# Attention kernel: the compressed probabilities and each slot's outputs turned by transposing transfers

## The edit

The transposes of the probabilities (`c_tr`) and of a slot's outputs (`o_tr`) are taken off TensorE, and the copies behind them (`c_eT`, `o_out`) off VectorE. SyncE's queue issues transposing transfers within the chip's SBUF instead: 128x1024 bf16 for each group of probabilities, always the whole tile, and two of 128x512 for a slot's outputs. The product of the probabilities is placed 11 steps behind its transfer and not 3.5, and in the static order at least 8 units lie between them, except where a slot's chain is run to its end ahead of its selected branch. SyncE's queue now follows the same static order, with the loads of queries and masks and the stores of outputs in it. The last slot's outputs are turned in SyncE's queue too, behind the loads of the merging stage's tiles 1 and 2.

```diff
 GROUP_STEPS = ((0, "c_qk", 0), (1, "c_qk", 1), (3, "c_exp"), (5, "c_sum"), (6, "c_acc", 0), (7, "c_acc", 1),
-               (8.5, "c_tr"), (10, "c_eT"), (12, "c_pv"), (13.5, "c_on"))
+               (7.5, "c_tr"), (18.5, "c_pv"), (20, "c_on"))
+TURN_UNITS = 8
...
-        if tails and tails[0][0] <= at[0] and not bank6["chain"] and not bank6["output"] and bank6["free"] <= at[0]:
+        if tails and tails[0][0] <= at[0]:
             _, g = tails.pop(0)
-            bank6["output"] = True
             yield ("o_tr", g)
-            later(2, ("o_out", g))
+            later(TURN_UNITS, ("o_st", g))
...
     def writes6(step):
-        return step[0] in ("c_tr", "c_pn") or step[0] == "c_qk" and step[3] == 0
+        return step[0] == "c_pn" or step[0] == "c_qk" and step[3] == 0
 
     def reads6(step):
-        return step[0] in ("c_eT", "c_pno", "c_exp")
+        return step[0] in ("c_pno", "c_exp")
 
     def advance(chain, to_end=False):
         while chain["steps"]:
             t, step = chain["steps"][0]
             if not to_end and chain["from"] + t * chain["scale"] > at[0]:
                 return
+            if not to_end and (step[0] == "c_pv" and at[0] < chain["turned"] or writes6(step) and bank6["free"] > at[0]):
+                chain["from"] += 1
+                return
+            if step[0] == "c_tr":
+                chain["turned"] = at[0] + TURN_UNITS
             if writes6(step):
-                if to_end:
-                    yield from [s for _, s in due if s[0] == "o_out"]
-                    due[:] = [d for d in due if d[1][0] != "o_out"]
-                    bank6["output"] = False
-                elif bank6["output"] or bank6["free"] > at[0]:
-                    chain["from"] += 1
-                    return
                 bank6["chain"] = True
...
-    in6 = [s for s in ORDER if s[0] in ("c_tr", "c_pn", "o_tr") or s[0] == "c_qk" and s[3] == 0]
+    in6 = [s for s in ORDER if s[0] == "c_pn" or s[0] == "c_qk" and s[3] == 0]
...
         e.wait_ge(*st_q.at(7))
         e.wait_ge(*e_go.at())
-        for p, g in enumerate(SEQ):
-            if p >= 2:
-                h = SEQ[p - 2]
-                e.wait_ge(*e_qk.at((h, "slc", 2 * h + 1)))
-                load_q(e, g)
-                store_o(e, h)
-            if g >= ALL_SELECTED:
-                if ranked_earlier(g) is not None:
-                    e.wait_ge(*k_top.at((ranked_earlier(g), 1)))
-                e.dma_start(out=vma, in_=D["vmadd"][g]).then_inc(*ld_vma.up(g, 16))
-
-        store_o(e, SEQ[14])
+        load_vma(e, SEQ[0])
+        for s in ORDER[:ORDER.index(("qk", 15, "fox", 31, 31))]:
+            kind, g = s[0], s[1]
+            if kind == "qk" and s[2:4] == ("slc", 2 * g + 1) and SEQ.index(g) + 2 < 16:
+                e.wait_ge(*e_qk.at(s[1:4]))
+                load_q(e, SEQ[SEQ.index(g) + 2])
+            elif kind == "c_tr":
+                e.wait_ge(*k_bf.at(s[1:3]))
+                if s[2] == 1:
+                    e.wait_ge(*k_pv.at((g, 0)))
+                elif g != SEQ[0]:
+                    e.wait_ge(*k_pv.at((earlier(g), 1)))
+                e.dma_start_transpose(out=eT.rearrange("p r c t -> p (r c) t"), in_=ebf.rearrange("p r c -> p (r c)")).then_inc(*k_tr.up(s[1:3], 16))
+            elif kind == "c_top" and s[2] == 1 and ranked_later(g) is not None:
+                e.wait_ge(*k_top.at((g, 1)))
+                load_vma(e, ranked_later(g))
+            elif kind == "o_tr":
+                turn_outputs(e, g)
+            elif kind == "o_st":
+                store_o(e, g)
+
         e.wait_ge(*st_o[0].at(SEQ[14]))
...
         load_h(1)
 
+        for b in range(1, 3):
+            e.dma_start(out=OT[b], in_=ot_dram[b]).then_inc(*ld_o[b].up("ot", 16))
+        turn_outputs(e, 15)
         store_o(e, 15)
-        for b in range(1, 4):
-            if b == 3:
-                e.wait_ge(*st_o[1].at(15))
-            e.dma_start(out=OT[b], in_=ot_dram[b]).then_inc(*ld_o[b].up("ot", 16))
+        e.wait_ge(*st_o[1].at(15))
+        e.dma_start(out=OT[3], in_=ot_dram[3]).then_inc(*ld_o[3].up("ot", 16))
...
+    def turn_outputs(e, g):
+        e.wait_ge(*e_fin.at((g, "fox")))
+        if earlier(g, 2) is not None:
+            e.wait_ge(*st_o[buf(g)].at(earlier(g, 2)))
+        e.dma_start_transpose(out=ost[buf(g)][:, 0:4, :], in_=ofb[buf(g)].rearrange("p h d -> p (h d)")).then_inc(*o_trf.up(g, 16))
+        e.wait_ge(*o_nb.at(g))
+        e.dma_start_transpose(out=ost[buf(g)][:, 4:8, :], in_=onb.rearrange("p h d -> p (h d)")).then_inc(*o_trn.up(g, 16))
+
     def store_o(e, g):
-        e.wait_ge(*o_out.at(g))
+        e.wait_ge(*o_trf.at(g))
+        e.wait_ge(*o_trn.at(g))
         e.dma_start(out=ot_dram[g // 4][:, :, g % 4 * 128:g % 4 * 128 + 128], in_=ost[buf(g)]).then_inc(*st_o[buf(g)].up(g, 16))
...
-        def turn_outputs(g):
-            e.wait_ge(*o_nb.at(g))
-            e.wait_ge(*read6(("o_tr", g)))
-            ofb2 = ofb[buf(g)].rearrange("p h d -> p (h d)")
-            onb2 = onb.rearrange("p h d -> p (h d)")
-            for c in range(4):
-                e.transpose(bank(6, BF16)[:, c * 128:(c + 1) * 128], ofb2[:, c * 128:(c + 1) * 128], identb)
-            for c in range(4):
-                i_ = e.transpose(bank(6, BF16)[:, 512 + c * 128:512 + (c + 1) * 128], onb2[:, c * 128:(c + 1) * 128], identb)
-            i_.then_inc(*o_tr.up(g))
...
                 if pr == 0:
                     e.wait_ge(*read6(s))
-                elif grp == 1:
-                    e.wait_ge(*k_on.at((g, 0)))
-                elif g != SEQ[0]:
+                elif grp == 0 and g != SEQ[0]:
                     e.wait_ge(*k_on.at((earlier(g), 1)))
...
-            elif kind == "c_tr":
-                grp = s[2]
-                e.wait_ge(*read6(s))
-                e.wait_ge(*k_bf.at((g, grp)))
-                for r in range(4):
-                    for ch in range(1 if g < 8 else 2):
-                        i_ = e.transpose(bank(6, BF16)[:, (r * 2 + ch) * 128:(r * 2 + ch + 1) * 128], ebf[:, r, ch * 128:(ch + 1) * 128], identb)
-                i_.then_inc(*k_tr.up((g, grp)))
             elif kind == "c_pv":
                 grp = s[2]
                 nch = 1 if g < 8 else 2
-                e.wait_ge(*k_eT.at((g, grp)))
+                e.wait_ge(*(k_on.at((g, 0)) if grp else k_ex.at((g, 1))))
+                e.wait_ge(*k_tr.at((g, grp)))
...
-                if n == 0:
-                    turn_outputs(SEQ[-1])
...
-            elif kind == "c_eT":
-                grp = s[2]
-                nch = 1 if g < 8 else 2
-                v.wait_ge(*k_tr.at((g, grp)))
-                if grp == 1:
-                    v.wait_ge(*k_pv.at((g, 0)))
-                elif g != SEQ[0]:
-                    v.wait_ge(*k_pv.at((earlier(g), 1)))
-                v.tensor_copy(eT[:, :, 0:nch, :],
-                              bank(6, BF16)[:, 0:1024].rearrange("p (r c t) -> p r c t", r=4, c=2)[:, :, 0:nch, :]).then_inc(*k_eT.up((g, grp)))
...
-            elif kind == "o_out":
-                v.wait_ge(*o_tr.at(g))
-                if earlier(g, 2) is not None:
-                    v.wait_ge(*st_o[buf(g)].at(earlier(g, 2)))
-                v.tensor_copy(ost[buf(g)], bank(6, BF16)[:, 0:1024].rearrange("p (c t) -> p c t", c=8)).then_inc(*o_out.up(g))
-
```

More of the change, by code:

```diff
@@ L127, in ranked_earlier, with ranked_later @@
     return None
+def ranked_later(g):
+    for h in SEQ[SEQ.index(g) + 1:]:
+        if h >= ALL_SELECTED:
+            return h
+    return None
 def buf(g):
@@ L165, in slot_order @@
     tails = []
-    bank6 = {"chain": False, "output": False, "free": 0}
+    bank6 = {"chain": False, "free": 0}
     def later(n, step):
@@ L172, in ready @@
         for d in [d for d in due if d[0] <= at[0] and d[1][0] in kinds]:
-            if d[1][0] == "sum" and d[1][2] == "slc" and (tails or bank6["output"]):
+            if d[1][0] == "sum" and d[1][2] == "slc" and tails:
                 continue
@@ L177, in ready @@
             if d[1][0] == "sum" and d[1][2] == "slc":
-                tails.append((at[0] + 3, d[1][1]))
-            if d[1][0] == "o_out":
-                bank6["output"], bank6["free"] = False, at[0] + 2
+                tails.append((at[0] + 2, d[1][1]))
             yield d[1]
     def outputs():
-        if tails and tails[0][0] <= at[0] and not bank6["chain"] and not bank6["output"] and bank6["free"] <= at[0]:
+        if tails and tails[0][0] <= at[0]:
             _, g = tails.pop(0)
-            bank6["output"] = True
             yield ("o_tr", g)
-            later(2, ("o_out", g))
+            later(TURN_UNITS, ("o_st", g))
     def rest():
@@ L194, in rest @@
             yield from ready(("pm", "vp"))
-            yield from ready(("pv", "sum", "o_out"))
+            yield from ready(("pv", "sum", "o_st"))
             yield from outputs()
     def writes6(step):
-        return step[0] in ("c_tr", "c_pn") or step[0] == "c_qk" and step[3] == 0
```

(28 more changed lines are left out.)

## What the kernel has to compute

```python
def block(args):          # one block of 128 queries; kc, vc: 255 compressed keys and values
    i, qi = args
    s = einsum('bgrqd,bgcd->bgrqc', qi, kc) * SCALE
    p_cmp = masked_softmax(s + bias, cmp_end[None, :] <= qpos[:, None])
    o_cmp = einsum('bgrqc,bgcd->bgrqd', p_cmp, vc)
    imp = einsum('bgrqc,cs->bgqs', p_cmp, overlap)   # ranks the blocks to select
    _, sel = lax.top_k(imp_with_forced_blocks, n_sel)
    ...                   # o_slc over the selected keys, o_win over the last 512
    return stack([o_cmp, o_slc, o_win])
o_nsa = sum(gates * o)
merged = sigmoid(g_a) * (o_fox @ w_br_fox) + sigmoid(g_b) * (o_nsa @ w_br_nsa)
```

## The kernel as it stood

| | before |
|---|---|
| time, median of 3 runs | 1725.88 us (1724.16 to 1725.94) |
| time of the profiled execution | 1724.18 us |
| span of its slowest core | 1722.6 us |
| TensorE busy | 1544.1 us (90%) |
| ScalarE busy | 933.7 us (54%) |
| VectorE busy | 735.9 us (43%) |
| GpSimd busy | 203.5 us (12%) |
| mean granted TensorE clock, 8 cores | 0.958 to 0.964 |

### One profiled run, no edit

The page is one execution under the profiler, slowest core; times in us unless marked ns, Lnnn a source line. Parts: engine busy times, 40 slices in busy tenths (PEclk is TensorE's granted clock), DMA queues, the critical chain, the costliest instruction groups (busy, mean ns, idle before and its releaser), DMA issues.

```text
span 1722.6 us, 39798 instructions; the slowest of 8 cores (1714.9 to 1722.6 us)
## 1 busy us (share of the span) xinstructions
PE 1544.1 (90%) x14288; PEld 881.7 (51%) x14440; DVE 735.9 (43%) x1616; ACT 933.7 (54%) x1279; POOL 203.5 (12%) x259
## 2 busy tenths in 40 slices
PE   5999998788788888787878789999999999999997
PEld 2566556555555555555555554444444444444443
DVE  2333333355667675646464632332340440540522
ACT  4455453388888999897979792332330330330311
POOL 4001103001111010101010102222100000000000
PEclk9999999988999999898979899999999999999999
DMA  9543347722323232323142567110366366365443
GB/s 182 136 114 114 112 109 109 110 45 42 64 41 64 44 66 46 59 43 66 27 71 33 95 160 227 49 50 25 105 176 209 111 186 193 118 183 164 147 148 122
DMA packets 156418, 179.32 MB, mean 104 GB/s; under 512 B 62273, under 2 KB 124538, under 8 KB 154052
## 3 DMA queue, kind: packets, MB, share of 16 engines
q1 hardware_dynamic: 132016, 129.31, 26.5%
q0 software_dynamic: 23984, 47.22, 16.8%
q10 hardware_dynamic: 228, 0.22, 0.1%
HBM read 192.05 MB, written 48.53 MB: 140 GB/s over the span
## 4 chain that ended last, share of the span: by engine, by line
PE 66%; ACT 13%; issue 7%; DVE 5%; DMA 4%; SPq 1%; POOL 1%; DVEq 0%; ACTq 0%; POOLq 0%
PE pair L1015 64%; ACT arena L935 11%; DMA arena<-w1v 1%; DMA arena<-wkv 1%; DVE arena L1531 1%; DMA arena<-h_own 1%; PE pair L1024 1%; DVE arena L1583 1%; DMA arena<-pev 1%; ACT arena L1011 1%; ACT arena L1005 1%; ACT arena L946 1%; PE pair L1261 1%; DMA arena<-xf 1%; DVE arena L1601 0%
## 5 line engine op out<-in xcount | busy, mean ns | idle before, releaser
L1015 PE MATMUL pair<-arena 128*128 128x512 bf16 (+9 forms) x13572 | 1507.5, 271 | 146.9 <-ACT arena L935 75.7
L1015 PEld LDWEIGHTS pair<-arena 128*128 128x128 bf16 (+2 forms) x13724 | 836.3, 100 | 788.6 <-issue 251.8
L935 ACT ACTIVATE arena<-pair 128x1024 bf16<-128x1024 f32 x620 | 597.7, 1033 | 85.7 <-PE pair L1015 81.6
L967 ACT ACTIVATE arena<-pair 128x512 f32<-128x512 f32 x128 | 76.0, 597 | 315.4 <-PE pair L1015 312.6
L1727 DVE SCALAR_TENSOR_TENSOR arena<-pair,arena 128x512 bf16<-128x512 f32 x128 | 87.9, 690 | 116.5 <-ACT arena L967 116.5
L1531 DVE TENSOR_TENSOR arena<-arena 128x528 bf16<-128x528 bf16 x272 | 114.2, 457 | 2.6 <-ACT arena L927 1.9
L1690 DVE TENSOR_TENSOR arena<-pair,arena 128x512 f32<-128x512 f32 x32 | 20.5, 685 | 199.4 <-PE pair L1015 199.4
L824 POOL DMA_DIRECT2D wf_bf<-wf x64 | 31.7, 496 | 344.6 <-ACT arena L935 340.4
L955 ACT ACTIVATE arena<-pair 128x512 f32<-128x512 f32 x32 | 19.1, 597 | 92.2 <-PE pair L1015 92.2
L1710 DVE TENSOR_TENSOR arena<-pair,arena 128x512 f32<-128x512 f32 x32 | 22.1, 691 | 109.8 <-PE pair L1015 109.7
L844 POOL TENSOR_TENSOR arena<-arena 128x512 bf16<-128x512 f32 x32 | 40.5, 1264 | 140.3 <-DVE arena L1713 140.3
(11 more groups left out here) (145 smaller groups left out, 753.8 us busy)
## 6 DMA issues: line engine op xcount, KB each, us to landing
arena<-wf_bf SPq DMA_DIRECT2D x256, 128.0 KB, 3.7
arena<-wf_bf SPq DMA_DIRECT2D x128, 256.0 KB, 4.3
arena<-xf SPq DMA_DIRECT2D x32, 512.0 KB, 4.1
wf_bf<-wf POOLq DMA_DIRECT2D x64, 256.0 KB, 4.6
arena<-xo SPq DMA_DIRECT2D x16, 512.0 KB, 5.8
out<-arena SPq DMA_DIRECT2D x15, 512.0 KB, 6.0
h_own<-arena POOLq DMA_DIRECT2D x8, 512.0 KB, 4.6
q_own<-arena POOLq DMA_DIRECT2D x8, 512.0 KB, 3.0
```

The source lines that it names most:

```text
L935: e.activation(Pts[n % 9], scores(u)[:, :], AF.Exp, scale=SCALE).then_inc(*e_ex.up(u))
L967: e.activation(sqr[n % 2], up_bank(stl, ffc)[:, 0:512], AF.Square).then_inc(*g_sq.up(n))
L1015: return e.matmul(o, lhsT, rhs, start=first, stop=last, skip_group_check=True)
```

## Measured

The kernel now needs 1.0% less time.

The kernel took 1708.28 us, the median of four runs, against 1725.91 us before: a ratio of 0.9897, with a 95% interval of 0.9879 to 0.9915, so 17.8 us less (14.7 to 20.9). The prediction was 1704 us, in a range of 1686 to 1742. The profiled execution took 1707.34 us; the span of its slowest core is 1705.8 us. Every kernel here has now and then an execution that is some per cent longer at a lower granted clock on a part of the chip: times are medians of all executions, while ratios, intervals, mean spans and clocks are of the others alone.

A forecast was written before the change was run, and what follows sets the result against it. In the attention stage ScalarE and TensorE wait for each other, neither alone setting the pace. 1725.9 us, less 25 (a little over half of 46), plus 3 lost, gave about 1704 us; range 1686 to 1742, 8 chances in 10.

The forecast's parts named there:

- Two engines that wait for each other: Attention stage: ScalarE waits 68.1 us for matmuls, TensorE 64.9 us for exponentials; neither alone sets the pace.
- little can be won early in the stage: Early attention stage: ScalarE, busy at 91%, leaves at most 9 us in 100 to be won.
- all 46 us: Attention stage: TensorE's transposes and bank 6 waits taken away, of which a little over half counted, 25 us.
- 32 us of TensorE's transposes: Attention stage, TensorE: 18 us for 192 probability transposes and 14 us for 128 output transposes go.
- 14 us of waits: TensorE at shared bank 6: waits of 12.2 us, for VectorE's copy, and 1.5 us go.
- a step put between TensorE's units delays the next exponential by most of its length: Attention stage: claimed of TensorE's transpose steps; taking them out removes 32 us of TensorE.
- the transfers are hidden: SyncE's queue: product at least 8 units later, about 9 us, hides transposing transfers except at the first slot's second group.
- under 9 us: SyncE's queue: assumed landing of a transposing transfer, not much over twice the 4.3 us of an ordinary 256 KB one.
- the 9 us of the prediction: Attention stage: at least 8 units between transfer and product, about 9 us at 1.03 us for each exponential.
- the way to a slower kernel: Transposing transfers land in 11 us; 32 products stall TensorE 2 us each, 64 us, to 1768 us; slower by over 0.2%: 0.23.
- 3 us for the first slot: First slot's second group, chain run to its end: the transfer is not hidden, 3 us lost.

## Afterwards

### Why the prediction was right in its sum and wrong in its terms

**Right: it gets faster, by about as much.** 22 us less were forecast and 17.8 us measured. Two engines that wait for each other do pass on part of what is taken off either: on the slowest core ScalarE's idle time ahead of its exponentials fell from 85.7 to 74.6 us. That little can be won early in the stage was right too: from 500 to 600 us ScalarE was busy 91.46 us before and 91.55 us after.

**The main cause.** Most of the gain is the end of six waits, 12.2 us in all, of TensorE for VectorE's copy of a slot's outputs out of PSUM bank 6. With only the outputs turned by transfers the kernel took 1709.3 us, nearly the 1708.3 us of the whole change. With the outputs' 128 transposes put back on TensorE as pure work, it still took 1713.4 us beside 1724.3 us, so 10.9 us of the gain (7.1 to 14.5) are without the work. With the old static order kept step for step, and the outputs' transposes and their waits gone from it, the ratio was 0.9919, against 0.9916 with the freer order. In that kernel 12.2 of the 12.7 us that the stage became shorter lie at the places of the six waits; with the transposes put back it is 14.2 us there, and a loss of 1.9 us elsewhere.

**Wrong: all 46 us were weighted alike.** The prediction added 32 us of TensorE's transposes and 14 us of waits, and took a little over half of the sum, since TensorE and ScalarE wait for each other. The two kinds are worth different shares, and that one weight for both came near is luck:
- TensorE's work is worth about a sixth to two fifths of its length where it was changed alone. 128 transposes (14 us) put back cost 3.6 us by the ratios to the kernel before and 5.7 us by the mean span of the cores, and the intervals allow anything up to about 10 us; 272 of 320 transposes (27 us) left out of the kernel before gained 4.5 us (2.4 to 6.6). With 312 (31 us) put back into the changed kernel it took 1725.8 us, 17 us more by the ratios and 13 us by the mean span, but 5.5 us of new waits for ScalarE came with them, and their share wasn't separated. So "a step put between TensorE's units delays the next exponential by most of its length" does not hold for the steps' work.
- The six waits are worth nearly all of their length: 10.9 us remained for 12.2 us of them, and the longest, 3.5 us, cost 3.0 us on the slowest core. VectorE's 16 copies fewer are in the 10.9 us and were not taken apart from them; what comes behind the last exponential, the hand-over to the merging stage in it, was 0.4 us shorter in the mean of the cores of the profiled execution.

The clock was no term of the sum. Behind the wait of 3.51 us the granted clock was 0.50 for some 12 us, and with the old order kept and the wait gone it was still 0.50 for some 7 us at the same place. On another core, where it was back at 1.00 soon after the same wait, the stretch took 18.1 us and not 20.3 us. Over the whole stage it is no more than a small part of the gain: the cores were at half clock for 115 us before and 112 us without the waits.

The Trainium skill, on its page "TensorE: Matmul & The Clock Gate", section "Part 1: The HAM clock gate", says that the gate sets the clock by how busy the array has lately been; the trace agrees with that here, with TensorE busy 0.49 of 4 us ahead of the fall to 0.50 and 4.00 of 4 us twice ahead of the rise to 0.99.

**Missed: a new wait.** In the new order the product of the first group of probabilities stands 1.5 steps behind the second group's exponential and shares bank 7 with it. TensorE waited for that activation 15 times, 14.9 us in all (once, 0.2 us, before). With the product two steps later and nothing else changed these waits were gone and the kernel took 1700.9 us, 5.9 us less by the ratios. So these waits were worth two fifths of their length, and turning the probabilities too gave about 3 us where it would have given about 9. The diff showed this (the product waits for `k_ex` of the second group), and the prediction didn't price it.

**Right: the transfers are hidden.** Assumed were under 9 us; the probabilities landed in 3.6 us (6.8 at worst), and no engine waited for them. (Eight exponentials of 1.03 us are 8.2 us and not the 9 us of the prediction; it made no difference.) With all transfers made tiny the time was 1711.1 us, no less. A landing of 11.0 us, which was the way to a slower kernel, came once, with half of a slot's outputs, for which no product waits. The page "Advanced Engine Details and Errata" of the Trainium skill, section "X-Bar Transpose (TRN2)", says that transposing transfers are as fast as ordinary ones; the traces agree, 3.6 us here for 256 KB within SBUF beside 4.3 us for an ordinary transfer of that size from DRAM.

**Not as said, but small: 3 us for the first slot.** No wait for a transfer shows there. At the end of the first slot's chain TensorE waited 2.6 us for a VectorE copy instead. Counted by exponentials, in the mean of the cores, the changed kernel was 4.8 us ahead of the kernel before at the 20th, level with it at the 30th and 2.9 us ahead at the 50th, so against the kernel before nothing was lost.

### What to carry to other kernels

Where two engines take turns, price work and waits apart, and each wait at its place: work fills slack that is there anyway (14 us for 3.6 us), while of the waits here six gave back nearly their length when they went (12.2 us for 10.9 us) and fifteen others two fifths (14.9 us for 5.9 us). A PSUM bank that several kinds of steps share is worth freeing for the waits between its users, even if the steps themselves are short. When a step is moved in a static order, look at whom it now stands behind: the freed time went into a wait for an activation issued 1.5 steps before, and two steps more gave 5.9 us. And what stands behind a wait in one trace, a slow clock or an idle engine, is the wait's doing only if it is gone in a trace without the wait.

### What the runs showed of the hardware

- Less work for TensorE with the waits left in place lowered its clock: with 272 transposes out, the mean granted clock was 0.9552 and not 0.9601, about 16 us more at half clock (an estimate). With 128 transposes put into a kernel without the waits it rose from 0.9633 to 0.9665.
- The same wait of TensorE, 3.5 us in the same program, was followed by some 12 us at a granted clock of 0.50 on one core, while on another the clock was back at 1.00 some 4 us behind the wait.
- A transposing transfer of 256 KB within SBUF held SyncE's queue for 1.26 us (median; 4.5 us at worst) and landed in 3.6 us. In packets it is small-grained: those under 512 bytes rose from 62273 to 113473 with 64 such transfers (32 of 256 KB, 32 of 128 KB). The mean busy share of the DMA engines at 500 to 600 us rose from 0.29 to 0.43, and the kernel was no faster with these transfers made tiny (1711.1 us beside 1708.3 us).
